# First loads laid out contiguously on two queues, diagonals loaded instead of built, and another order up to the first tap

## What was changed

The input's two halves, the gate's two halves, the value half and the early columns become arrays of their own, each contiguous in memory. The gate's halves and the early columns are loaded by ScalarE's queue, the rest by the queue of before, with the remaining columns ahead of the second weight tile. The 23 diagonal matrices come from memory (1.5 MB) instead of being built by GpSimd. Of the squares only the first half is folded; TensorE sums the other four tiles itself, already after the fourth product of the first gate. The first gate is scaled first, then four tiles of hT, then the first value and the gating, then the other four tiles. TensorE starts with 16 filler products (22 before), has no padding products in the first tile, and four fillers ahead of the second. In the second stage GpSimd's first low part waits for the second norm's tiles.

```diff
-    EARLY = at["dw"] + TAPS
+    EARLY = at["dw"]
-    RMS1_AFTER = 6
-    LOAD_COLS, LOADS, KEEP_WARM, KEEP_WARM_CONV = 512, 22, 13, 9
+    RMS1_AFTER = 3
+    LOAD_COLS, LOADS, KEEP_WARM, KEEP_WARM_CONV, KEEP_WARM_IN = 512, 16, 13, 9, 4
-    FIRST_GATE_AFTER = 5
+    SCALED_FIRST = 4
-    SUMMED, FOLDS = 2, 4
+    SUMMED = 2
+    UNFOLDED = (4, 6)
...
             for n, k in enumerate(HALVES):
-                sp.dma_start(xT[:, k, :], x[:, k, :]).then_inc(x_loaded[n], 16)
-                sp.dma_start(big[:, 0, 0, k].rearrange("p k c -> p (k c)"),
-                             w_in[0][:, n * D // 2:(n + 1) * D // 2]).then_inc(gate0_loaded[n], 16)
-            sp.dma_start(big[:, 0, 1].rearrange("p k c -> p (k c)"), w_in[0][:, D:]).then_inc(big_loaded[0], 16)
+                sp.dma_start(xT[:, k, :].rearrange("p k w -> p (k w)"), x[n]).then_inc(x_loaded[n], 16)
+            sp.dma_start(big[:, 0, 1].rearrange("p k c -> p (k c)"), value_in).then_inc(big_loaded[0], 16)
+            sp.dma_start(cols[:, EARLY:], cols_in).then_inc(taps_loaded, 16)
             for c in range(1, KT):
-                load_big(c, w_in[c])
-                if c == 1:
-                    sp.dma_start(cols[:, EARLY:], cols_in[:, EARLY:]).then_inc(taps_loaded, 16)
+                load_big(c, w_in[c - 1])
+            sp.dma_start(diag[:, :, :].rearrange("p j c -> p (j c)"), diag_in).then_inc(diag_loaded, 16)
...
-            pool.wait_ge(ident_ready, 1)
-            pool.wait_ge(cols_loaded, 16)
-            o = at["dw"]
-            g.tensor_tensor(diag[:, :, :], ident[:, :].unsqueeze(1).broadcast_to([P, PE_TAPS, P]),
-                            cols[:, o:o + PE_TAPS].unsqueeze(2).broadcast_to([P, PE_TAPS, P]),
-                            ALU.mult).then_inc(diag_ready, 1)
...
+            pool.wait_ge(h2_ready, KT)
             for p in range(NP):
                 pool.wait_ge(wd_hi_ready, p + 1)
...
-            a.dma_start(cols[:, 0:EARLY], cols_in[:, 0:EARLY]).then_inc(cols_loaded, 16)
+            a.dma_start(cols[:, 0:EARLY], early_in).then_inc(cols_loaded, 16)
+            for n, k in enumerate(HALVES):
+                a.dma_start(big[:, 0, 0, k].rearrange("p k c -> p (k c)"),
+                            gate_in[n]).then_inc(gate0_loaded[n], 16)
...
-            for n, k in enumerate(HALVES):
-                dve.wait_ge(x_loaded[n], 16)
-                v.tensor_tensor(sq[:, k, :], xT[:, k, :], xT[:, k, :], ALU.mult).then_inc(x_folded, 1)
-            n, folds = KT // 2, 2
-            while n >= SUMMED:
-                dve.wait_ge(x_folded, folds)
-                v.tensor_tensor(sq[:, 0:n, :], sq[:, 0:n, :], sq[:, n:2 * n, :], ALU.add).then_inc(x_folded, 1)
-                n, folds = n // 2, folds + 1
...
+            square(HALVES[0])
+            dve.wait_ge(x_squared, 1)
+            v.tensor_tensor(sq[:, 0:SUMMED, :], sq[:, 0:SUMMED, :], sq[:, SUMMED:2 * SUMMED, :],
+                            ALU.add).then_inc(x_folded, 1)
+            dve.wait_ge(x_loaded[1], 16)
+            for k in UNFOLDED:
+                square(slice(k, k + 2))
...
-            for k in range(KT):
-                v.scalar_tensor_tensor(out=hT[:, k, :], in0=xT[:, k, :], scalar=col("norm_mix", k), in1=rstd[:, :],
-                                       op0=ALU.mult, op1=ALU.mult).then_inc(h1_ready, 1)
-
-                for after, half, bank, done in ((FIRST_GATE_AFTER, 0, B_GATE, gate_done), (KT - 1, 1, B_A, a_done)):
-                    if k == after:
-                        dve.wait_ge(done, 1)
-                        v.tensor_tensor(first_tile[:, half, :], ps[:, bank, 0:W], rstd[:, :],
-                                        ALU.mult).then_inc(first_scaled, 1)
...
+            scale_first(0, B_GATE, gate_done)
+            scale_x(range(SCALED_FIRST))
+            scale_first(1, B_A, a_done)
+            glu_up_to(0)
+            scale_x(range(SCALED_FIRST, KT))
...
-                pe.wait_ge(x_folded, FOLDS)
+                pe.wait_ge(x_folded, 1)
                 for k in range(SUMMED):
-                    ins = mm(ps[:, B_STAT, 0:W], ones[:, :], sq[:, k, :], start=(k == 0), stop=(k == SUMMED - 1))
+                    mm(ps[:, B_STAT, 0:W], ones[:, :], sq[:, k, :], start=(k == 0), stop=False)
+                for n, first in enumerate(UNFOLDED):
+                    pe.wait_ge(x_squared, n + 2)
+                    for k in (first, first + 1):
+                        ins = mm(ps[:, B_STAT, 0:W], ones[:, :], sq[:, k, :], start=False, stop=(k == KT - 1))
...
             for c in range(KT):
+                if c == 1:
+                    keep_busy(KEEP_WARM_IN)
...
-                        if (c or half) and c < PACED_IN and k % PACE == PACE - 1:
+                        if 0 < c < PACED_IN and k % PACE == PACE - 1:
                             rest(bank + c % 2, W)
...
-            pe.wait_ge(diag_ready, 1)
+            pe.wait_ge(diag_loaded, 16)
```

More of the change, by code:

```diff
@@ L19 @@
 CORES = 8
-PE_TILE = 6
+PE_TILE, PE_TAPS = 6, 23
 def column_layout(KT, TAPS, NP, FFK):
@@ L31, in column_layout, with conformer_ffn_core @@
     return at, n
-def conformer_ffn_core(nc, x, cols_in, w_in, w_out, w_up, w_down, out, TAPS, FFK):
+def conformer_ffn_core(nc, x, early_in, cols_in, diag_in, gate_in, value_in, w_in, w_out, w_up, w_down, out, TAPS, FFK):
     T, D = out.shape
@@ L37, in conformer_ffn_core @@
     NP = w_up.shape[0]
-    W = x.shape[2]
+    W = x.shape[2] * 2 // KT
     TC = T + FFK - 1
@@ L41, in conformer_ffn_core @@
     HALO = W - T
-    assert HALO == PAD + FFK - 1 and T == P and KT == 8 and w_in.shape[0] == KT
+    assert HALO == PAD + FFK - 1 and T == P and KT == 8 and w_in.shape[0] == KT - 1
     at, NCOLS = column_layout(KT, TAPS, NP, FFK)
-    EARLY = at["dw"] + TAPS
-    FIRST_TAPS = (18, 19, 18, 19, 18, 19, 23, 20)
-    PE_TAPS = FIRST_TAPS[PE_TILE]
+    EARLY = at["dw"]
+    FIRST_TAPS = (18, 19, 18, 19, 18, 19, PE_TAPS, 20)
     DVE_TILES = tuple(c for c in range(KT) if c != PE_TILE)
@@ L149, in tap_col @@
         def tap_col(c, j):
-            return col("dw", (0 if c == PE_TILE else c + (c < PE_TILE)) * TAPS + j)
+            return col("dw", c * TAPS + j)
         x_loaded = [sem(f"x_loaded{n}") for n in range(2)]
@@ L158, in conformer_ffn_core @@
         zeros_ready = sem("zeros_ready")
-        ones_ready, ident_zero, ident_ready, diag_ready = (
-            sem("ones_ready"), sem("ident_zero"), sem("ident_ready"), sem("diag_ready"))
+        ones_ready, ident_zero, ident_ready = sem("ones_ready"), sem("ident_zero"), sem("ident_ready")
+        diag_loaded = sem("diag_loaded")
         counts_ready, spread_ready = sem("counts_ready"), sem("spread_ready")
+        x_squared = sem("x_squared")
         x_folded, rms1_summed, std1_ready, rstd1_ready, h1_ready = (
@@ L435, in _, with square @@
[L435 to L438, removed]
-            dve.wait_ge(x_loaded[0], 16)
-            for k in range(KT):
-                v.scalar_tensor_tensor(out=hT[:, k, :], in0=xT[:, k, :], scalar=col("norm_mix", k), in1=rstd[:, :],
-                                       op0=ALU.mult, op1=ALU.mult).then_inc(h1_ready, 1)
-                for after, half, bank, done in ((FIRST_GATE_AFTER, 0, B_GATE, gate_done), (KT - 1, 1, B_A, a_done)):
-                    if k == after:
-                        dve.wait_ge(done, 1)
-                        v.tensor_tensor(first_tile[:, half, :], ps[:, bank, 0:W], rstd[:, :],
-                                        ALU.mult).then_inc(first_scaled, 1)
+            def square(tiles):
+                v.tensor_tensor(sq[:, tiles, :], xT[:, tiles, :], xT[:, tiles, :], ALU.mult).then_inc(x_squared, 1)
@@ new lines, in _, with scale_first @@
+            dve.wait_ge(x_loaded[0], 16)
+            square(HALVES[0])
[5 more added lines that the diff above has]
+                square(slice(k, k + 2))
+            def scale_first(half, bank, done):
+                dve.wait_ge(done, 1)
+                v.tensor_tensor(first_tile[:, half, :], ps[:, bank, 0:W], rstd[:, :],
+                                ALU.mult).then_inc(first_scaled, 1)
@@ L450, in glu, with scale_x @@
+            def scale_x(tiles):
+                for k in tiles:
+                    v.scalar_tensor_tensor(out=hT[:, k, :], in0=xT[:, k, :], scalar=col("norm_mix", k),
+                                           in1=rstd[:, :], op0=ALU.mult, op1=ALU.mult).then_inc(h1_ready, 1)
             def glu(c):
@@ L466, in glu_up_to @@
                     next_glu[0] += 1
+            dve.wait_ge(std1_ready, 1)
+            v.reciprocal(rstd[:, :], std[:, :]).then_inc(rstd1_ready, 1)
+            dve.wait_ge(rstd1_ready, 1)
+            dve.wait_ge(cols_loaded, 16)
+            scale_first(0, B_GATE, gate_done)
[3 more added lines that the diff above has]
+            scale_x(range(SCALED_FIRST, KT))
             def join(n, ends):
@@ L770 @@
     w_down = np.asarray(ff_w_down)[0].reshape(npair, P, d)
-    tiles = [PE_TILE] + [c for c in range(kt) if c != PE_TILE]
```

(19 more changed lines are left out.)

## The computation

```python
h = rmsnorm(x, norm_mix)                       # x: 1024 positions x 1024 channels
u = h @ w_in + b_in                            # 1024 -> 2048
a, g = split(u, 2); u = a * sigmoid(g)
u = causal_dwconv(u, dw, dw_b)                 # 31 taps for each channel
u = silu(layernorm(u, ln_g, ln_b))
x = x + u @ w_out + b_out
u = causal_dwconv(rmsnorm(x, norm_ffn) @ w_up, ff_dw, ff_dw_b)   # 1024 -> 5632, 3 taps
g, v = split(u, 2)
out = x + (silu(g) * v) @ w_down               # 2816 -> 1024
```

## The kernel as it stood

| what | before |
|---|---|
| median of 3 runs | 196.74 us (196.52 to 197.45) |
| profiled execution | 196.6 us |
| its span on the slowest core | 194.3 us |
| busy: PE, DVE, ACT, POOL | 185.9, 118.2, 109.0, 95.0 us |
| moved by DMA | 48.87 MB |
| eight matmul records of L634 on the chain | 1.09 us (a half tile is 16 records) |
| first square (L429), first half of the input | 4.89 us, lasting 0.83 us |
| folds (L433) | 1.35 us for two |
| TensorE's wait for hT at 83.89 us | 0.32 us |

### One profiled run, no edit

The page is one execution under the profiler, slowest core; times in us unless marked ns, Lnnn a source line. Parts: engine busy times, 40 slices in busy tenths (PEclk is TensorE's granted clock), DMA queues, the critical chain, the costliest instruction groups (busy, mean ns, idle before and its releaser), DMA issues.

```text
span 194.3 us, 3909 instructions; the slowest of 8 cores (192.6 to 194.3 us)
## 1 busy us (share of the span) xinstructions
PE 185.9 (96%) x1380; PEld 176.1 (91%) x1380; DVE 118.2 (61%) x347; ACT 109.0 (56%) x273; POOL 95.0 (49%) x120
## 2 busy tenths in 40 slices
PE   5969999999999999999899999999999999999993
PEld 4859999999997999999889999999999999999981
DVE  1469999999997634591454445454444546466641
ACT  3514988899697953332454445444444445655541
POOL 3920898999881000310444444444444545566540
PEclk9999999999999999999999999999999999999999
DMA  6999999999999932049999999999999999200002
GB/s 123 267 343 323 337 334 343 352 320 339 341 342 336 341 114 82 0 143 306 320 301 330 304 324 297 337 314 320 320 301 335 308 322 353 79 0 0 3 0 108
DMA packets 9811, 48.87 MB, mean 251 GB/s; under 512 B 1216, under 2 KB 1344, under 8 KB 6080
## 3 DMA queue, kind: packets, MB, share of 16 engines
q1 hardware_dynamic: 9504, 48.31, 76.6%
q10 hardware_dynamic: 288, 0.31, 0.5%
HBM read 48.09 MB, written 0.52 MB: 250 GB/s over the span
## 4 chain that ended last, share of the span: by engine, by line
PE 84%; DMA 8%; DVE 4%; ACT 1%; SPq 1%; issue 0%; DVEq 0%
PE ps L724 35%; PE ps L634 17%; PE ps L736 15%; PE ps L678 7%; DMA small<-in_w_down 5%; DMA xT<-in_x 3%; PE ps L668 3%; PE ps L601 3%; DVE sq L429 2%; PE ps L605 1%; PE ps L658 1%; PE ps L656 1%; DVE sq L433 1%; ACT wd_hi L395 1%; PE ps L616 0%
## 5 line engine op out<-in xcount | busy, mean ns | idle before, releaser
L291 POOL TENSOR_TENSOR wd_lo<-small,wd_hi 128x1024 fp32r<-128x1024 f32 x22 | 52.0, 2365 | 76.7 <-ACT wd_hi L395 76.7
L724 PEld LDWEIGHTS ps<-hT,big 128*128 128x128 f32 x672 | 78.2, 191 | 2.0 <-issue 0.5
L724 PE MATMUL ps<-hT,big 128*128 128x130 f32 x672 | 78.5, 275 | 0.3 <-DVE hT L564 0.3
L342 ACT ACTIVATE prods<-uT,cols 128x130 f32<-128x130 f32 x94 | 29.5, 390 | 5.2 <-DVE uT L458 5.2
L395 ACT ACTIVATE wd_hi<-small 128x1024 fp32r<-128x1024 f32 x22 | 23.2, 1055 | 16.1 <-DMA small<-in_w_down 16.0
L634 PE MATMUL ps<-hT,big 128*128 128x160 f32 x224 | 32.1, 299 | 0.0
L577 DVE SCALAR_TENSOR_TENSOR y_g<-ps,cols,y_g 128x128 f32<-128x128 f32 x21 | 7.4, 351 | 38.8 <-ACT y_g L407 38.8
L634 PEld LDWEIGHTS ps<-hT,big 128*128 128x128 f32 x224 | 30.9, 190 | 0.0
L508 DVE SCALAR_TENSOR_TENSOR ps<-uT,cols,ps 128x130 f32<-128x130 f32 x110 | 30.2, 345 | 0.0
L274 POOL TENSOR_TENSOR pool_acc<-pool_acc,prods 128x130 f32<-128x130 f32 x62 | 24.9, 436 | 0.1
L414 ACT ACTIVATE act_hi<-act 128x128 fp32r<-128x128 f32 x22 | 6.8, 310 | 24.6 <-DVE act L586 24.6
(11 more groups left out here) (97 smaller groups left out, 204.7 us busy)
## 6 DMA issues: line engine op xcount, KB each, us to landing
big<-in_w_up SPq DMA_DIRECT2D x22, 1024.0 KB, 8.0
small<-in_w_down SPq DMA_DIRECT2D x22, 512.0 KB, 9.5
big<-in_w_in SPq DMA_DIRECT2D x7, 1024.0 KB, 17.4
small<-in_w_out SPq DMA_DIRECT2D x8, 512.0 KB, 25.8
xT<-in_x SPq DMA_DIRECT2D x2, 320.0 KB, 5.3
big<-in_w_in SPq DMA_DIRECT2D x2, 256.0 KB, 7.3
big<-in_w_in SPq DMA_DIRECT2D x1, 512.0 KB, 9.6
out<-out_sb SPq DMA_DIRECT2D x1, 256.0 KB, 2.4
```

What stands on the lines that cost most here:

```text
L291: g.tensor_tensor(wd_lo[:, p % WD, :], small[:, p % SMALL, :], wd_hi[:, p % WD, :].bitcast(F32), ALU.subtract).then_inc(wd_lo_ready, 1)
L342: s.activation(prods[:, number % RING, :], uT[:, c, j:j + TC], ACT.Copy, scale=tap_col(c, j)).then_inc(product_ready, 1)
L724: ins = mm(ps[:, (2 * p + half) % UP_BANKS, 0:TC], big[:, p % BIG, half, k, :], h2, start=(k == 0), stop=(k == KT - 1))
```

## Expected

VectorE and TensorE set the pace, with loads ending last after the change; the smaller gain, TensorE's 1.4 to 1.8 us against the first tap's 2.8 us, plus a few tenths gave about 1.9 us: 194.8 us, range 193.2 to 196.3 us.

## On the chip

The kernel now needs 0.91% less time.

The changed kernel took 194.66 us (median of 4 runs, 194.37 to 194.82), the kernel before 196.63 us. The ratio on record is 0.9909, with a 95% interval of 0.9881 to 0.9938 (the two medians divide to 0.9900, inside it). Every median in this document leaves out the executions in which some cores ran at a clearly lower granted clock and which took 217 us or more.

The account below looks back on a forecast made before the run.

Parts of the forecast that it names:

- The time and the sign: Whole kernel: 194.8 us, range 193.2 to 196.3 us; faster by over 0.5% 0.75, within 0.5% 0.20, slower 0.05.
- An earlier first tap is worth no more than TensorE's own advance plus a few tenths: First stage: VectorE and TensorE both set the pace, so the smaller gain counts, about 1.9 us with a few tenths.
- After that the loads end last: Opening: value half at about 11.8 us, first tap about 16 us (gain 2.8 us); second input tile near 15 us.
- 2.3 us leave the norm: First norm: second square, 3.17 us beside GpSimd's diagonals, gets short like the first, 0.83 us; about 3 us with folds.
- The second norm's wait: nothing: Second norm: small product of 2.35 us gets short, but TensorE waited only 0.32 us and a weight load ends soon after.
- The strongest way to the other side: Opening: queues share engines, second input half and weight tile land 1-2 us later, TensorE pauses, clock falls; 197.5 us.

## Afterwards

### Why the prediction was right, and which of its steps were not

**Main cause.** The first stage ends 1.29 us earlier (mean of the eight cores, variance at 59.30 instead of 60.59 us), because both rows of work that fill it start earlier. On every core of all eight kernels profiled the variance comes 42.18 us after VectorE's first tap or 43.95 us after TensorE's second input tile, whichever is later: before it was VectorE's row, with the change it is TensorE's. The largest part is that GpSimd no longer builds the diagonals: with these alone put back the variance came 0.96 us later, at 60.26 us, and the time was 195.67 us instead of 194.66 us, a difference for which the times alone are too scattered. With the new order of work in place, loading the diagonals brings 0.63 us at the variance beside the old loads and 0.96 us beside the new ones; the new loads bring 0.33 us beside built diagonals and 0.66 us beside loaded ones. The second cause is GpSimd's wait for the second norm: 0.75 us at the first down product, 0.6 us at the end. The means of one execution scatter by some 0.2 us.

**The time and the sign** were forecast as 194.8 us, faster; 194.66 us were measured. That the sum came out so close is luck: the first stage brought 1.29 us where 1.9 us were forecast, and the second norm 0.6 to 0.75 us where nothing was.

**"An earlier first tap is worth no more than TensorE's own advance plus a few tenths"** held. The first tap gained 1.87 us, TensorE's second tile 0.75 us, and the stage's end 1.29 us: the smaller gain and 0.54 us, which is what TensorE had to spare before. But TensorE's advance was forecast as 1.4 to 1.8 us, about twice what it was (1.20 us from the slowest core before to the slowest core after, 16.37 and 15.17 us, 0.75 us as a mean).

**"After that the loads end last"** failed. The forecast took the value half's landing, at 11.8 us, to set the first tap, and the second weight tile's to set TensorE's second tile. The value half landed at 10.3 us, 2 us before TensorE came to it. The second weight tile landed at 14.2 us, 3.9 us behind it where some 3 us were forecast (1 MB and the 212 KB of columns at the 320 to 340 GB/s that the forecast took are 3.7 to 4.0 us), but TensorE was in its last four fillers from 14.35 to 15.55 us. On the slowest core, and on five others, TensorE works without a gap from its first filler: fillers until 8.64 us, four products of the gate, the sum of squares, the other gate and value products, four fillers more. With 22 opening fillers instead of 16, and nothing else changed, the second tile came 0.87 us later. And with the loads of before put back the time was 194.88 us: what held the first tap then was neither of the forecast's loads but the columns with the taps, at up to 16.1 us. Two queues did not move bytes faster either: from 5 to 10 us the slowest core's DMA moved 272 GB/s before and 266 GB/s after. The Trainium skill says as much (DMA: Bandwidth & Descriptors, Issuing engines are not separate DMA queues): loads issued by several engines run on the same 16 DMA engines and interleave. What the new loads change here is which bytes come first.

**"2.3 us leave the norm"** was right as a mechanism and too high as a term. Built by GpSimd in the changed kernel, the diagonals held up a fold of VectorE for 5.28 us instead of 0.49 us, until 0.35 us after GpSimd's instruction had ended. In the kernel before it is the second square that ends 0.68 us behind GpSimd's instruction (8.20 and 3.17 us give 11.37; 5.19 and 5.50 us give 10.69). The Trainium skill (SBUF — State Buffer, SBUF: two separate sides) has this as an exclusive lock on a port pair of VectorE and GpSimd, held for a whole instruction, that meets VectorE's instructions with two inputs in SBUF when the GpSimd instruction reads SBUF too; the trace agrees, in both stages. The 2.3 us were read from the slowest core, where the second square is longest (1.93 to 3.17 us on the eight cores). And TensorE has its own work meanwhile, so 0.96 us are left of it.

**"The second norm's wait: nothing"** failed. Without GpSimd's wait, all else as changed, the stretch to the first down product took 11.39 us instead of 10.64 us. The forecast saw the 0.32 us that TensorE waits for the first scaled tile. It missed that TensorE, caught up with VectorE, then gets the next seven tiles only as fast as VectorE scales them: the 64 records behind the wait took 7.61 us, and 7.31 us in the changed kernel. What it said of a weight load that ends last soon after took back little: 0.6 of the 0.75 us are left at the end.

**The strongest way to the other side** (a pause, a lower clock) did not come with the whole change. A pause came, for another reason, with the new order alone: without the loaded diagonals and the new loads TensorE waited 1.0 to 1.8 us on every core for squares of VectorE that stood behind the fold which GpSimd's instruction held up, and the first stage ended at 60.59 us, where it had ended before.

**The parts don't add.** Undone one at a time, diagonals, loads and order cost 0.96, 0.66 and 0.49 us at the variance, 2.1 us together, of a gain of 1.29 us. Loads and diagonals undone together cost all of it. The reason is the two rows of work: the old order delays the first tap by 1.04 us and the second tile not at all, built diagonals delay the second tile by 0.96 us, and only the later row counts. A part pays as far as the other row leaves room. The 1.5 MB for the diagonals cost nothing that shows: they land ten microseconds before they are read.

**What is left** is in TensorE's row, which now ends the stage with VectorE's 0.59 us earlier. Fillers stand in it: the four ahead of the second tile, which on the slowest core keep TensorE about a microsecond beyond the second weight tile's landing, and the nine ahead of the last statistics, which TensorE leaves at about 58.1 us on the slowest core although ScalarE's part of the last tile is ready at 57.39 us. No run leaves these out; with VectorE's row as it is, an estimate of what the stage could still gain there is 0.59 us at most.

### What to carry to other kernels

Where a filled engine is about to start, add up its own row of work from its first instruction before taking a load to be the bound; a filler put there to cover a wait becomes the bound when the wait goes. A long GpSimd instruction is to be placed by what VectorE has to do beside it on the critical path: the same 2.36 us cost 0.75 us beside a product on two columns ahead of the scaled tiles, and nothing a little later. And with eight cores, place a gain of 1% by the mean of the cores at the borders of stages, as the slowest core's time carries chance waits of its own; even these means scattered by 0.2 us here. Where two engines fill a stage, fit its end to the start of each: that tells which one ends it, and how much room the other has.

### What the runs showed of the hardware that was not expected

A VectorE product on 128x2 elements was recorded as busy for 2.35 us beside a GpSimd instruction of the same length, and took 0.16 us without it: the wait for the other engine stands in the busy time, not in the idle time ahead.

A wait in mid-stage can cost TensorE more than its own length, and need not. On one core of the run with 22 opening fillers TensorE stood still for 1.83 us at 105 us, for a product of the second stage; the granted clock then fell to 0.50 (1.2 GHz) from 108 to 110 us and to 0.69 on average over the next 2 us, and the 32 records of an up product took 5.05 us instead of 3.73 us. That core ended 1.6 us behind the next one, and the time of that execution with it. On another core of the same execution TensorE stood still for 1.87 us at the same place; the clock stayed at 1.00, and the 32 records took 3.73 us. So the length of the wait alone doesn't decide it; what does stays open.
